# Stores of copies moved back in one queue, last output stores moved to another, and a finer wait ahead of matmuls

## The chip, the cores and the metric

The kernel runs on all 8 cores of one Trainium2 chip; each core computes one of the 8 sequences of the batch with the same program, and the cores exchange nothing. The metric is device time in microseconds (us) of the slowest core. A core has TensorE (PE, matmuls; PEld is its weight load), VectorE (DVE), ScalarE (ACT), GpSimd (POOL) and SyncE (SP). DMAs are issued from the instruction streams of POOL and SP here (and three small ones from ACT); an issue stands in its stream like any instruction, so a wait ahead of it holds up all that stands behind it.

## The reference, cut to what matters

```python
h = h + 0.5 * swiglu(rms_norm(h, ffn1_norm), w_gate1, w_up1, w_down1)
u = rms_norm(h, mix_norm) @ w_in              # q, k, v and 512 pool channels
a = window_attention(q, k, v, sink)           # +-128 tokens, rotary on 16 of 64 dims
p = multiscale_pool(pc, pool_w, pool_scale)   # windows 2, 4, 8, 16
h = h + concat([a, p], -1) @ w_out
h = h + 0.5 * swiglu(rms_norm(h, ffn2_norm), w_gate2, w_up2, w_down2)
out = rms_norm(h, final_norm)                 # (8, 4096, 1024) float32
```

The model width is 1024, the hidden width of each SwiGLU 2816. All weights come in float32 and are used as bfloat16.

## The kernel before, in words

**Tiles and passes.** A core's 4096 tokens are 32 tiles of 128 (`t`). The two SwiGLUs run in 16 passes over groups of 4 tiles (the first pass has 5, the last 4 of the first SwiGLU 3). `PASSES` alternates them: pass 0 and 1 are of the first SwiGLU, then 2, 4, 6, ... of the second and 3, 5, 7, ... of the first, so that a group's attention and pooling (the mid section) are hosted inside a later pass. A pass has 22 chunks of 128 hidden columns. For each chunk PE does a "gate" and an "up" of 8 matmuls (L603) from the weights in `WGU` (4 buffers, 512 KB each in bfloat16), ACT takes tanh of the gate (L734), DVE makes `SG` (L820) and the product `HID` (L825). After each of four blocks of 5 or 6 chunks come the "downs" (L615, weights in `WD`): one for each tile and half of the width, added to the residual `H` by DVE (L837). The downs of a block stand behind the first chunk of the next block; only those of the last block of the last pass have nothing between them and their own last "up".

**The order.** `order()` writes one list of steps, and each engine's program walks this list and takes its own. Inside a pass the PE units (gate, up, down) are numbered, and every other step is given a place as a number x among them: it comes ahead of unit x. So the number sets the order within each engine's stream and no time.

**Weights.** When a weight is first used, POOL loads it from the float32 input with a cast (`WGU<-wgu` L952, `WD<-wd` L960), and SP stores the bfloat16 result to a scratch copy in HBM (`keep_gu` L1097, `keep_wd` L1108); later passes load the copy by SP (`WGU<-wgu1b` or `wgu2b` L1079, `WD<-wd1b` or `wd2b` L1092). A load of `WGU` waits until PE is done with the chunk four before it. Tables `gu0`, `gu1`, `wd0`, `wd1` say in which pass each weight's copy is made. Some copies of the second SwiGLU's weights are made while a pass of the first runs: they pass through the buffers `XS` (two sides). `through_in` is POOL's cast load into `XS` (L1033), which waits for the store of the copy two before it (`through_written`, same side); `through_out` is SP's store out of `XS` (L1101 waits for the load's landing, L1103 issues). There are 5 such copies in pass 1, 13 in pass 3 and 7 in pass 5, and none anywhere else. In `order()` the load stands at x, evenly spaced over the pass, and the store at x + 3.76 (`lag`). `XS` also takes rows of x ahead of the first norm of later tiles.

**Norms.** For each tile ACT (or, for tile 1 of the first norm alone, DVE, L844) sums squares (`sq`), POOL makes the reciprocal root in two instructions (`rstd`, L1037 and L1040), ACT scales (`xn`, L749), PE transposes ("flip", L626), DVE multiplies by the gain into `XNT` (L853).

**The end.** After a tile's last down comes its `sq`, `rstd`, then DVE's `final` (L927, 1024 columns), then the `store` of 512 KB by POOL (L1059). POOL's program ends with waits for all stores; then every engine runs a DRAIN (L376) and they meet in a barrier, with which the span ends.

Of the kernel before, what the change touches and what calls it, by code (L numbers as in the profile page):

```python
# [10 lines left out]
ALU = mybir.AluOpType  # L11
# [3 lines left out]
D = 1024  # L15
DFF = 2816
NT = 32
NCH = 22
BLOCKS = [list(range(0, 6)), list(range(6, 12)), list(range(12, 17)), list(range(17, 22))]
HS = 9  # L20
# [39 lines left out]
def block_of(t):  # L60
# [9 lines left out]
    "wd1": (1, 3, 5, 4),  # L70
    "win": (55.59, 7.41),
    "wout": (0.41, 2.84),
    "lag": 3.76,
    "tables": 84.93,
    "pool": 94.01,
    "gfin": 27.35,
# [136 lines left out]
def order():  # L213
# [4 lines left out]
    yield ("sq", 0, 0)  # L218
    yield ("rstd", 0, 0)
    yield ("xn", 0, 0)  # L220
    yield ("flip", 0, 0)
    yield ("sq", 1, 0)
    yield ("sq", 2, 0)
    yield ("rstd", 1, 0)
    yield ("xn", 1, 0)
    yield ("flip", 1, 0)
    yield ("rstd", 2, 0)
    yield ("xn", 2, 0)
    yield ("flip", 2, 0)
# [9 lines left out]
    for s in range(NPASS):  # L239
# [26 lines left out]
        through = [j for j, item in enumerate(THROUGH) if item[0] == s]  # L266
        for i, j in enumerate(through):
            x = AT["through"][0] + (len(fills) - AT["through"][1]) * i / len(through)
            places += [(x, ("through_in", j)), (x + AT["lag"], ("through_out", j))]

        p = hosted(s)
        if p is not None:
# [42 lines left out]
def build_program():  # L315
# [60 lines left out]
    with ExitStack() as es:  # L376
# [74 lines left out]
        edge_in, halo_set, mean_step, pooled = sem("edge_in"), sem("halo_set"), sem("mean_step"), sem("pooled")  # L451
        sink_set, least_done, exp_done = sem("sink_set"), sem("least_done"), sem("exp_done")
        rden_done, prob_done = sem("rden_done"), sem("prob_done")
        final_done = sem("final_done")


        def bank(*key):
# [5 lines left out]
        def free(*key):  # L463
            return psum_free[turn[key][0]], turn[key][1] + 1
# [119 lines left out]
        def tensor_program(e):  # L584
            e.wait_ge(id_in, 16)
            for s in STEPS:
# [19 lines left out]
                elif kind == "down":  # L606
# [2 lines left out]
                    li = tiles.index(t)  # L609
                    if li == 0 and nh == 0:  # L610
                        e.wait_ge(*wd_ready(ps * 4 + b))
                        e.wait_ge(*free(*last_up(gu_number(ps, BLOCKS[b][-1]))))
                    e.wait_ge(*turns_before(*s))
                    for ci, c in enumerate(BLOCKS[b]):
                        i = e.matmul(out=PS[bank(*s)][:], lhsT=HID[:, hid_slot(ps, c), li * 128:(li + 1) * 128],  # L615
                                     rhs=WD[:, ci, nh * 512:(nh + 1) * 512], start=(ci == 0),
                                     stop=(ci == len(BLOCKS[b]) - 1))
# [191 lines left out]
        def vector_program(e):  # L809

            terms = 0
            for s in STEPS:
# [93 lines left out]
                elif kind == "scale_pool":  # L906
                    e.wait_ge(small_in, 32)
                    e.tensor_scalar(out=SC[:, :, 384], in0=SINK[:], scalar1=-1.0, scalar2=None,
                                    op0=ALU.mult).then_inc(sink_set, 1)
                    e.wait_ge(sink_set, 1)  # L910
                    e.wait_ge(pool_in, 16)
                    for g in range(4):
                        i = e.tensor_scalar(out=WPOOL[:, g, :], in0=WPOOL[:, g, :], scalar1=PSCALE[:, g:g + 1],
                                            scalar2=1.0 / (4 << g), op0=ALU.mult, op1=ALU.mult)
                    i.then_inc(pool_scaled, 1)
                elif kind == "out":
                    _, t, nh = s
                    h = H[:, t % HS, nh * 512:(nh + 1) * 512]
                    e.wait_ge(*free("down", first_pass_of(t), 3, t, nh))
                    e.wait_ge(*full(*s))  # L920
                    e.tensor_tensor(out=h, in0=PS[bank(*s)][:], in1=h, op=ALU.add).then_inc(psum_free[bank(*s)], 1)
                elif kind == "final":
                    t = s[1]
                    if t == 0:
                        e.wait_ge(gain_in, 16)
                    e.wait_ge(rooted, nth("rstd", t, 3))
                    e.scalar_tensor_tensor(out=H[:, t % HS, :], in0=H[:, t % HS, :], scalar=RS[:, 3, t:t + 1],  # L927
                                           in1=GFIN[:], op0=ALU.mult, op1=ALU.mult).then_inc(final_done, 1)

        def pool_program(e):  # L930

# [9 lines left out]
            for s in STEPS:  # L941
# [109 lines left out]
                elif kind == "load_h" and s[1] >= 5:  # L1051
                    t = s[1]
                    if t >= HS:
                        e.wait_ge(out_stored[t % HS], 16 * (t // HS))
                    e.dma_start(out=H[:, t % HS, :], in_=x_d[t * 128:(t + 1) * 128, :]).then_inc(h_in[t % HS], 16)
                elif kind == "store":
                    t = s[1]
                    e.wait_ge(final_done, nth("final", t))
                    e.dma_start(out=out_d[t * 128:(t + 1) * 128, :], in_=H[:, t % HS, :]).then_inc(out_stored[t % HS], 16)  # L1059
            for slot in range(HS):  # L1060
                e.wait_ge(out_stored[slot], 16 * len(range(slot, NT, HS)))

        def sync_program(e):

# [4 lines left out]
            for s in STEPS:  # L1069
# [34 lines left out]
                elif kind == "keep_wd":  # L1104
# [2 lines left out]
                    e.wait_ge(*wd_ready(n))  # L1107
                    e.dma_start(out=wd_b[PASSES[n // 4][0]][chunks[0] * 128:(chunks[-1] + 1) * 128, :].rearrange("(c p) n -> p c n", p=128),  # L1108
                                in_=WD[:, 0:len(chunks), :]).then_inc(wd_kept, 16)
                elif kind == "load_const" and s[1] == 3:  # L1110
                    e.dma_start(out=COS[:], in_=cos_d).then_inc(tables_in, 16)
                    e.dma_start(out=SIN[:], in_=sin_d).then_inc(tables_in, 16)
                elif kind == "load_const" and s[1] == 4:
                    e.dma_start(out=GFIN[:], in_=gfin_d).then_inc(gain_in, 16)

        block = E(nc.Block())

# [101 lines left out]
```

## Time and profile before

| | |
|---|---|
| median of the timed runs | 2339.85 us (2 runs: 2334.44 and 2345.26) |
| the profiled execution's own time | 2334.07 us |
| its span, slowest core (core 0) | 2332.3 us |
| spans of the 8 cores | 2306.4 to 2332.3 us |
| PE busy | 2259.3 us, 97% |
| DVE busy | 1363.9 us, 58% |
| ACT busy | 794.1 us, 34% |
| POOL busy | 467.0 us, 20% |
| chain of work that ended last | PE 89%, DMA 6%, issue 1%, ACT 1%, DVE 1%, POOL 1% |
| most idle time of L603 (core 0) | DMA `WGU<-wgu` 13.0 us, DMA `WGU<-wgu1b` 11.5 us |

The profile is of one execution. The page is of the slowest core; the trace has all eight. The span runs from the first to the last instruction, and the execution's time is 1.8 us over it. Idle time of an engine counts only where something waits for it. A line number is that of the kernel before.

### The profile page before, as it was taken

The page shows a single profiled execution, that of the slowest core. Times are in us where ns is not written, and L with a number is a line of the kernel's source. Part 1 is how long each engine was busy: PE and PEld are TensorE (multiplying, and loading weights), DVE is VectorE, ACT ScalarE, POOL GpSimd, SP SyncE. Part 2 cuts the span into 40 slices and gives each one's busy share as a digit, 9 for nine tenths or more (in the row PEclk, how much of TensorE's full clock was granted, in tenths as well). Part 3 has the DMA queues.
Part 4 walks back from the last instruction along what each step waited for, and adds up shares of the span by engine and source line. Part 5 has one row for each costly group of instructions (what it writes and reads, how often), then busy time and mean ns, then how long its engine had stood idle before and what let it go on. Part 6 is the DMA issues. An engine that isn't in the chain of part 4 may idle for free.

```text
span 2332.3 us, 40503 instructions; the slowest of 8 cores (2306.4 to 2332.3 us)
## 1 busy us (share of the span) xinstructions
PE 2259.3 (97%) x12980; PEld 1127.8 (48%) x12980; DVE 1363.9 (58%) x2355; ACT 794.1 (34%) x1532; POOL 467.0 (20%) x825
## 2 busy tenths in 40 slices
PE   5999999999999999999999999999999999999996
PEld 3564544445444445445444445444454455554443
DVE  3455665466654666556754576645765467666644
ACT  2123542234422344124541144312443135444311
POOL 2122331232311222002210031101320013213101
PEclk9999999999999999999999999999999999999998
DMA  8999987888777944545335453355524453333452
GB/s 164 188 177 212 219 173 159 148 240 231 170 209 170 289 141 138 178 155 181 111 120 177 145 181 105 120 166 167 177 95 148 151 197 124 128 118 113 138 165 100
DMA packets 131995, 378.34 MB, mean 162 GB/s; under 512 B 12352, under 2 KB 12864, under 8 KB 131792
## 3 DMA queue, kind: packets, MB, share of 16 engines
q1 hardware_dynamic: 92624, 260.08, 34.0%
q0 software_dynamic: 38736, 115.65, 25.4%
q8 instruction: 113, 1.85, 0.3%
q14 instruction: 90, 0.74, 0.1%
q10 hardware_dynamic: 432, 0.02, 0.0%
HBM read 396.94 MB, written 51.38 MB: 192 GB/s over the span
## 4 chain that ended last, share of the span: by engine, by line
PE 89%; DMA 6%; issue 1%; ACT 1%; DVE 1%; POOL 1%; SPq 0%; DVEq 0%; ACTq 0%; POOLq 0%
PE ps L603 47%; PE ps L615 25%; PE ps L714 5%; PE ps L639 3%; PE ps L644 2%; DMA WGU<-wgu1b 2%; DMA WGU<-wgu 2%; PE ps L679 2%; PE ps L626 2%; PE ps L667 1%; PE ps L691 1%; DMA XS<-wgu 1%; DMA WD<-wd 1%; ACT JUNK L741 0%; PE ps L656 0%
## 5 line engine op out<-in xcount | busy, mean ns | idle before, releaser
L603 PE MATMUL ps<-XNT,WGU 128*128 128x512 bf16 (+2 forms) x5984 | 1270.9, 368 | 28.9 <-DMA WGU<-wgu 13.0
L603 PEld LDWEIGHTS ps<-XNT,WGU 128*128 128x128 bf16 x5984 | 575.9, 98 | 642.3 <-issue 58.8
L615 PE MATMUL ps<-WD,HID 128*128 128x512 bf16 x2816 | 638.7, 379 | 3.0 <-DMA WD<-wd 2.0
L734 ACT ACTIVATE TH<-ps 128x512 f32<-128x512 f32 (+1 forms) x374 | 213.3, 570 | 1015.9 <-PE ps L603 1015.9
L820 DVE SCALAR_TENSOR_TENSOR SG<-TH,ps 128x512 bf16<-128x512 f32 (+1 forms) x374 | 244.6, 654 | 416.2 <-ACT TH L734 415.4
L837 DVE SCALAR_TENSOR_TENSOR H<-ps,H 128x512 f32<-128x512 f32 x512 | 348.9, 689 | 201.2 <-PE ps L615 199.0
L615 PEld LDWEIGHTS ps<-WD,HID 128*128 128x128 bf16 x2816 | 269.9, 98 | 326.3 <-issue 15.8
L825 DVE TENSOR_TENSOR HID<-ps,SG 128x512 bf16<-128x512 f32 (+1 forms) x374 | 247.0, 660 | 147.1 <-PE ps L603 121.4
L1037 POOL TENSOR_SCALAR SS<-SS 128x1 f32<-128x1 f32 x128 | 39.1, 306 | 1069.8 <-ACT JUNK L741 1063.9
L791 ACT ACTIVATE P<-SC,NM 128x385 bf16<-128x385 f32 (+1 forms) x256 | 153.6, 603 | 91.7 <-DVE NM L893 90.7
L888 DVE SCALAR_TENSOR_TENSOR SC<-ps,MASK 128x384 f32<-128x384 f32 (+1 forms) x256 | 128.1, 542 | 47.6 <-PE ps L667 47.2
L741 ACT ACTIVATE JUNK<-H 128x1024 bf16<-128x1024 f32 x104 | 109.1, 1049 | 89.2 <-DVE H L837 80.6
L893 DVE TENSOR_REDUCE NM<-SC 128x2 f32<-128x770 f32 (+1 forms) x128 | 120.3, 940 | 13.6 <-DVE SC L888 0.5
L796 ACT ACTIVATE PT<-ps 128x1024 bf16<-128x1024 bf16 x94 | 94.4, 1022 | 96.4 <-PE ps L679 96.2
L714 PE MATMUL ps<-WOUT,MIXT 128*128 128x512 bf16 x512 | 120.1, 379 | 1.1 <-ACT MIXT L801 1.1
L853 DVE TENSOR_TENSOR XNT<-ps,GFM 128x1024 bf16<-128x1024 bf16 x64 | 78.0, 1219 | 57.9 <-PE ps L626 57.9
L749 ACT ACTIVATE XN<-H,RS 128x1024 bf16<-128x1024 f32 x73 | 83.7, 1147 | 73.8 <-POOL RS L1040 73.6
L952 POOL DMA_DIRECT2D WGU<-wgu x70 | 39.0, 558 | 289.8 <-PE ps L603 246.5
L639 PE MATMUL ps<-WIN,XNTB 128*128 128x480 bf16 (+1 forms) x512 | 94.0, 327 | 0.0
L626 PE MATMUL ps<-IDB,XN 128*128 128x128 bf16 x768 | 60.6, 224 | 19.6 <-ACT XN L749 19.5
L1040 POOL TENSOR_TENSOR RS<-SS,POWER 128x1 f32<-128x1 f32 x128 | 75.0, 586 | 19.0 <-POOL SS L1037 0.8
L714 PEld LDWEIGHTS ps<-WOUT,MIXT 128*128 128x128 bf16 x512 | 49.0, 98 | 60.6 <-issue 3.8
(75 smaller groups left out, 1237.9 us busy)
## 6 DMA issues: line engine op xcount, KB each, us to landing
WGU<-wgu2b SPq DMA_DIRECT2D x146, 512.0 KB, 3.8
WGU<-wgu1b SPq DMA_DIRECT2D x136, 512.0 KB, 4.5
WGU<-wgu POOLq DMA_DIRECT2D x70, 512.0 KB, 9.3
WD<-wd2b SPq DMA_DIRECT2D x69, 512.0 KB, 4.6
WD<-wd1b SPq DMA_DIRECT2D x61, 512.0 KB, 5.0
out<-H POOLq DMA_DIRECT2D x32, 512.0 KB, 5.8
WD<-wd POOLq DMA_DIRECT2D x30, 512.0 KB, 10.2
H<-x POOLq DMA_DIRECT2D x27, 512.0 KB, 7.5
```

The source lines that it names most:

```text
L603: i = e.matmul(out=PS[bank(*s)][:, 0:nn], lhsT=w[:, 0 if kind == "gate" else 1, k, :], rhs=XNT[ps % 2][:, k, o:o + nn], start=(k == 0), st ...
L615: i = e.matmul(out=PS[bank(*s)][:], lhsT=HID[:, hid_slot(ps, c), li * 128:(li + 1) * 128], rhs=WD[:, ci, nh * 512:(nh + 1) * 512], start=( ...
L639: i = e.matmul(out=PS[bank(*s)][:, 0:nn], lhsT=XNTB[:, t % 2, k, :], rhs=WIN[:, k, o:o + nn], start=(k == 0), stop=(k == 7))
L714: i = e.matmul(out=PS[bank(*s)][:], lhsT=MIXT[:, t % 2, c, :], rhs=WOUT[:, c, nh * 512:(nh + 1) * 512], start=(c == 0), stop=(c == 7))
L734: e.activation(out=TH[:, k % 2, 0:nn], in_=PS[bank(*s)][:, 0:nn], func=AF.Tanh, scale=0.5).then_inc(tanh_done, 1)
L741: e.activation(out=JUNK[:], in_=rows(t, use), func=AF.Square, scale=1.0 / 32.0, accum_out=SS[:, use, t:t + 1]).then_inc(summed, 1)
L791: e.activation(out=P[:, h, 384 - n:385], in_=SC[:, h, 384 - n:385], func=AF.Exp, scale=-1.0, bias=NM[:, t % 2, h:h + 1], accum_out=DEN[:, ...
L820: e.scalar_tensor_tensor(out=SG[:, k % 2, 0:nn], in0=TH[:, k % 2, 0:nn], scalar=1.0, in1=PS[bank(*g)][:, 0:nn], op0=ALU.add, op1=ALU.mult) ...
L825: e.tensor_tensor(out=HID[:, hid_slot(ps, c), o:o + nn], in0=PS[bank(*s)][:, 0:nn], in1=SG[:, k % 2, 0:nn], op=ALU.mult).then_inc(psum_fre ...
L837: e.scalar_tensor_tensor(out=h, in0=PS[bank(*s)][:], scalar=0.25, in1=h, op0=ALU.mult, op1=ALU.add).then_inc(psum_free[bank(*s)], 1)
L888: e.scalar_tensor_tensor(out=SC[:, h, 384 - n:384], in0=PS[bank(*s, kv)][:, 0:n], scalar=-0.125, in1=MASK[:, m0:m0 + n], op0=ALU.mult, op1 ...
L893: e.tensor_reduce(out=NM[:, t % 2, c:8:4], in_=SC[:, c:8:4, 384 - n:385], axis=AX.X, op=ALU.min).then_inc(least_done, 1)
```

## The change

It makes four edits. (1) In a pass with n copies, a copy's store stands at x + min(12, 2 d - 4.5) instead of x + 3.76, where d is the spacing of the loads, (number of units - 10.79) / n: that is x + 12 in passes 1 and 5, and x + 5.5 in pass 3. (2) At the start, the square of tile 1 (DVE) goes ahead of the flip of tile 0, and the square of tile 2 (ACT) behind the `xn` of tile 1. (3) The downs of a block wait for `HID` of all but the block's last chunk, and only the first down's last matmul waits for that one. (4) The stores of the last 4 tiles are issued by SP instead of POOL, and the last tile's `final` and store are done in two halves of 512 columns; SP waits for these five stores at its end, POOL for the 28 others.

```diff
-    "lag": 3.76,
@@ order(), the start
     yield ("xn", 0, 0)
+    yield ("sq", 1, 0)
     yield ("flip", 0, 0)
-    yield ("sq", 1, 0)
-    yield ("sq", 2, 0)
     yield ("rstd", 1, 0)
     yield ("xn", 1, 0)
     yield ("flip", 1, 0)
+    yield ("sq", 2, 0)
     yield ("rstd", 2, 0)
@@ order(), the copies
             x = AT["through"][0] + (len(fills) - AT["through"][1]) * i / len(through)
-            places += [(x, ("through_in", j)), (x + AT["lag"], ("through_out", j))]
+            behind = min(12.0, 2 * (len(fills) - AT["through"][1]) / len(through) - 4.5)
+            places += [(x, ("through_in", j)), (x + behind, ("through_out", j))]
@@ tensor_program, the downs
-                        e.wait_ge(*free(*last_up(gu_number(ps, BLOCKS[b][-1]))))
+                        e.wait_ge(*free(*last_up(gu_number(ps, BLOCKS[b][-2]))))
                     e.wait_ge(*turns_before(*s))
                     for ci, c in enumerate(BLOCKS[b]):
+                        if li == 0 and nh == 0 and c == BLOCKS[b][-1]:
+                            e.wait_ge(*free(*last_up(gu_number(ps, c))))
@@ vector_program, final
+                    if t == NT - 1:
+                        for cols in (slice(0, 512), slice(512, 1024)):
+                            e.scalar_tensor_tensor(out=H[:, t % HS, cols], in0=H[:, t % HS, cols], scalar=RS[:, 3, t:t + 1],
+                                                   in1=GFIN[:, cols], op0=ALU.mult, op1=ALU.mult).then_inc(final_done, 1)
@@ pool_program
-                elif kind == "store":
+                elif kind == "store" and s[1] < NT - 4:
...
-                e.wait_ge(out_stored[slot], 16 * len(range(slot, NT, HS)))
+                e.wait_ge(out_stored[slot], 16 * len(range(slot, NT - 4, HS)))
@@ sync_program
+                elif kind == "store" and s[1] >= NT - 4:
+                    t = s[1]
+                    for part, cols in enumerate((slice(0, 512), slice(512, 1024)) if t == NT - 1 else (slice(0, D),)):
+                        e.wait_ge(final_done, nth("final", t) + part)
+                        e.dma_start(out=out_d[t * 128:(t + 1) * 128, cols],
+                                    in_=H[:, t % HS, cols]).then_inc(last_stored, 16)
...
+            e.wait_ge(last_stored, 16 * 5)
```

Three places show how streams change. The first is SP's stream at the start of pass 1. `WGU<-wgu1b` and `WD<-wd1b` are the next weight loads, `wgu1b<-WGU` a keep, `wgu2b<-XS` the store of the first copy. Before:

```order
16 L1079 DMA WGU<-wgu1b 128x2048 [waits psum3_full,gu2_kept,gu0_kept]
17 L1103 DMA wgu2b<-XS 128x2048 [waits through0_in]
18 L1092 DMA WD<-wd1b 128x2x1024 [waits psum1_full,wd_kept]
19 L1079 DMA WGU<-wgu1b 128x2048 [waits psum3_full,gu3_kept,gu1_kept]
20 L1092 DMA WD<-wd1b 128x2x1024
21 L1097 DMA wgu1b<-WGU 128x2048 [waits gu1_cast]
22 L1092 DMA WD<-wd1b 128x2x1024
23 L1079 DMA WGU<-wgu1b 128x2048 [waits psum1_full,gu0_kept]
```

And in the changed kernel (its line numbers are 7 higher here):

```order
16 L1086 DMA WGU<-wgu1b 128x2048 [waits psum3_full,gu2_kept,gu0_kept]
17 L1099 DMA WD<-wd1b 128x2x1024 [waits psum1_full,wd_kept]
18 L1086 DMA WGU<-wgu1b 128x2048 [waits psum3_full,gu3_kept,gu1_kept]
19 L1099 DMA WD<-wd1b 128x2x1024
20 L1104 DMA wgu1b<-WGU 128x2048 [waits gu1_cast]
21 L1099 DMA WD<-wd1b 128x2x1024
22 L1110 DMA wgu2b<-XS 128x2048 [waits through0_in]
23 L1086 DMA WGU<-wgu1b 128x2048 [waits psum1_full,gu0_kept]
```

The store of the first copy has gone behind five transfers, two of `WGU` and `WD` weights among them that PE will need.

The second is SP's stream in pass 3, from the first copies to the end of the first block. Before:

```order
53 L1103 DMA wgu2b<-XS 128x2048 [waits through1_in]
54 L1092 DMA WD<-wd1b 128x2x1024 [waits psum1_full]
55 L1079 DMA WGU<-wgu1b 128x2048 [waits psum3_full]
56 L1092 DMA WD<-wd1b 128x2x1024
57 L1103 DMA wgu2b<-XS 128x2048 [waits through0_in]
58 L1079 DMA WGU<-wgu1b 128x2048 [waits psum1_full,gu0_kept]
59 L1092 DMA WD<-wd1b 128x2x1024
60 L1079 DMA WGU<-wgu1b 128x2048 [waits psum3_full,gu1_kept]
```

In the changed kernel:

```order
53 L1099 DMA WD<-wd1b 128x2x1024 [waits psum1_full]
54 L1110 DMA wgu2b<-XS 128x2048 [waits through1_in]
55 L1086 DMA WGU<-wgu1b 128x2048 [waits psum3_full]
56 L1099 DMA WD<-wd1b 128x2x1024
57 L1086 DMA WGU<-wgu1b 128x2048 [waits psum1_full,gu0_kept]
58 L1099 DMA WD<-wd1b 128x2x1024
59 L1110 DMA wgu2b<-XS 128x2048 [waits through0_in]
60 L1086 DMA WGU<-wgu1b 128x2048 [waits psum3_full,gu1_kept]
```

The second store of the pass has gone behind one load of `WGU` and one of `WD`. The third place is further on in the same pass, at the second to last block, where the store of the first part of `WD`'s copy stands. Before:

```order
86 L1079 DMA WGU<-wgu1b 128x2048 [waits psum1_full,gu2_kept]
87 L1103 DMA wd2b<-XS 128x2x1024 [waits through1_in]
88 L1079 DMA WGU<-wgu1b 128x2048 [waits psum3_full,gu3_kept]
89 L1097 DMA wgu1b<-WGU 128x2048 [waits gu1_cast]
90 L1103 DMA wd2b<-XS 128x2x1024 [waits through0_in]
```

In the changed kernel:

```order
85 L1086 DMA WGU<-wgu1b 128x2048 [waits psum1_full,gu2_kept]
86 L1086 DMA WGU<-wgu1b 128x2048 [waits psum3_full,gu3_kept]
87 L1104 DMA wgu1b<-WGU 128x2048 [waits gu1_cast]
88 L1110 DMA wd2b<-XS 128x2x1024 [waits through1_in]
89 L1110 DMA wd2b<-XS 128x2x1024 [waits through0_in]
```

That store has gone behind a load that waits for PE and behind a keep.

## Rows read from the trace of the kernel before

**Rows 1.** Spans and mean granted clock of cores.

```profile
core 0: 2332.3 us, clock 0.992
...
core 3: 2306.4 us, clock 0.996
...
core 5: 2332.1 us, clock 0.993
```

**Rows 2.** The page's part 1: busy us, share of the span, instructions.

```profile
PE 2259.3 (97%) x12980; PEld 1127.8 (48%) x12980; DVE 1363.9 (58%) x2355; ACT 794.1 (34%) x1532; POOL 467.0 (20%) x825
```

**Rows 3.** Waits of PE, core 0: engine line <- waited for: us, times, longest.

```profile
PE ps L603 <- DMA WGU<-wgu1b: 11.5, 4, 4.9
```

**Rows 4.** Waits of PE, core 3.

```profile
PE ps L603 <- DMA WGU<-wgu1b: 1.9, 2, 1.0
```

**Rows 5.** Timeline of SP, core 5: start, us, what; pass 1, then pass 3's load.

```profile
196.79 0.32 SPq L1103 DMA_DIRECT2D wgu2b<-XS  x1
...
197.88 0.70 SPq L1079 DMA_DIRECT2D WGU<-wgu1b  x1
...
503.37 0.86 SPq L1079 DMA_DIRECT2D WGU<-wgu1b  x1
```

**Rows 6.** Timeline of DVE, core 5, the ends of the two ups waited for.

```profile
193.56 0.69 DVE L825 TENSOR_TENSOR HID<-ps,SG 128x512 bf16<-128x512 f32 x1 [0.17 <-DVE SG L820]
...
500.48 0.69 DVE L825 TENSOR_TENSOR HID<-ps,SG 128x512 bf16<-128x512 f32 x1 [2.14 <-PE ps L603]
```

**Rows 7.** Timeline of PE, core 5; in brackets idle before and what ended it.

```profile
211.61 1.89 PE L603 MATMUL ps<-XNT,WGU 128*128 128x512 bf16 x8 [1.97 <-DMA WGU<-wgu1b]
...
517.03 5.30 PE L603 MATMUL ps<-XNT,WGU 128*128 128x512 bf16 x16 [4.35 <-DMA WGU<-wgu1b]
```

**Rows 8.** Window, core 5: busy us of engines, then PEclk, DMA share, GB/s.

```profile
518.00:521.40 3.40, 3.40 (x10) 1.18 (x8) 0.68 (x2) 0.60 (x1) 0.00 (x0) 0.50 1.02 269
```

**Rows 9.** Timelines of the start, core 0 (SP's own first).

```profile
9.51 0.80 SPq L1068 DMA_DIRECT2D H<-x  x2
...
13.99 1.22 DVE L844 SCALAR_TENSOR_TENSOR HID<-H 128x1024 bf16<-128x1024 f32 x1
...
18.49 1.04 ACT L741 ACTIVATE JUNK<-H 128x1024 bf16<-128x1024 f32 x1
...
21.31 2.72 PE L603 MATMUL ps<-XNT,WGU 128*128 128x384 bf16 x8 [1.57 <-DVE XNT L853]
...
28.63 21.57 PE L603 MATMUL ps<-XNT,WGU 128*128 128x256 bf16 x158 [2.06 <-DVE XNT L853]
```

**Rows 10.** Timeline of the end, core 0.

```profile
2307.09 8.79 PE L615 MATMUL ps<-WD,HID 128*128 128x512 bf16 x40 [1.05 <-DVE HID L825]
...
2319.47 0.57 POOL L1040 TENSOR_TENSOR RS<-SS,POWER 128x1 f32<-128x1 f32 x1
...
2320.15 1.28 DVE L927 SCALAR_TENSOR_TENSOR H<-H,RS,GFIN 128x1024 f32<-128x1024 f32 x1 [0.92 <-POOL RS L1040]
2321.99 0.53 POOL L1059 DMA_DIRECT2D out<-H  x1 [1.37 <-DVE H L927]
```

**Rows 11.** Line L376, core 0: duration ns min/median/max, first and last start.

```profile
L376 SPq DRAIN  x1: 131/131/131, 2293.7 to 2293.7; - x1
...
L376 POOLq DRAIN  x1: 6924/6924/6924, 2325.2 to 2325.2; - x1
```

**Rows 12.** Landing times of the last 8 output stores, issued by POOL, core 0.

```profile
DMA to landing us min/median/max: 2.9/3.2/7.5
```

**Rows 13.** Landing times of all 25 stores of L1103, issued by SP, core 0.

```profile
DMA to landing us min/median/max: 2.8/8.0/18.0
```

**Rows 14.** Timelines of SP and POOL in pass 3, core 0.

```profile
617.30 11.12 SPq L1103 DMA_DIRECT2D wd2b<-XS  x2
...
619.41 0.77 POOL L1033 DMA_DIRECT2D XS<-wd  x1
627.05 0.54 POOL L1037 TENSOR_SCALAR SS<-SS 128x1 f32<-128x1 f32 x1 [6.88 <-ACT JUNK L741]
```

More of the change, by code:

```diff
@@ L453, in build_program @@
         rden_done, prob_done = sem("rden_done"), sem("prob_done")
-        final_done = sem("final_done")
+        final_done, last_stored = sem("final_done"), sem("last_stored")
         def bank(*key):
@@ L926, in vector_program @@
                     e.wait_ge(rooted, nth("rstd", t, 3))
-                    e.scalar_tensor_tensor(out=H[:, t % HS, :], in0=H[:, t % HS, :], scalar=RS[:, 3, t:t + 1],
-                                           in1=GFIN[:], op0=ALU.mult, op1=ALU.mult).then_inc(final_done, 1)
+                    if t == NT - 1:
+                        for cols in (slice(0, 512), slice(512, 1024)):
+                            e.scalar_tensor_tensor(out=H[:, t % HS, cols], in0=H[:, t % HS, cols], scalar=RS[:, 3, t:t + 1],
+                                                   in1=GFIN[:, cols], op0=ALU.mult, op1=ALU.mult).then_inc(final_done, 1)
+                    else:
+                        e.scalar_tensor_tensor(out=H[:, t % HS, :], in0=H[:, t % HS, :], scalar=RS[:, 3, t:t + 1],
+                                               in1=GFIN[:], op0=ALU.mult, op1=ALU.mult).then_inc(final_done, 1)
         def pool_program(e):
```

## The prediction, made before the changed kernel ran

> **What bounds the kernel now.** I read the spans of the cores first: 2306.4 us on core 3, 2332.1 and 2332.3 on cores 5 and 0, with the same program [rows 1]. The time is that of the slowest core, so the question is what cores 0 and 5 have that core 3 has not. Next the busy time: PE is busy 97% of the span [rows 2], so there are some 73 us to win at most, and they can only be PE's idle time and what follows PE's last matmul. Then PE's waits. Loads of the bfloat16 copies, `WGU<-wgu1b`, hold PE up for 11.5 us in four stalls on core 0 [rows 3] and for 1.9 us on core 3 [rows 4]. The timeline of SP shows why two of them come about: SP issues the store of a passing copy at 196.79 and a weight load only behind it, at 197.88; in pass 3 likewise, with the load at 503.37 [rows 5], although DVE had begun the product for which that load's release was due at 193.56 and 500.48 [rows 6]. SP had stood at the store, waiting for the copy to land in `XS`. PE then waits 1.97 and 4.35 us for those two loads [rows 7]. Last, the end: PE is long done, and the span is closed by POOL's DRAIN of 6.92 us, begun at 2325.2 once the last store had landed, while SP's took 0.13 us [rows 11].
>
> I take the sum on core 5, since cores 0 and 5 are level and core 0 has more to win.
>
> **First stall, pass 1.** The store goes behind the load [the first order listing]. The load can be issued when the up is done, some 0.3 us behind 193.56, so near 193.9 instead of 197.88: 4.0 us earlier. It took until 211.61 for PE to have it, 13.7 us. With the same transit it is there at 207.6; PE wanted it at 211.61 - 1.97 = 209.6. The stall goes: **2.0 us**. Two `WD` parts and a keep also go out earlier, off the path. Bounds: 0, if the load lands no earlier because it now shares the DMA engines with the cast load; 2.0.
>
> **Second stall, pass 3.** The load moves from 503.37 to about 500.8, 2.6 us earlier. Transit was 517.03 - 503.37 = 13.7 us, so it is there at 514.4, and PE wanted it at 512.7. The stall shrinks from 4.35 to 1.8: **2.6 us**, bounds 0 and 4.4. The stall has a price beyond itself: from 518.0 to 521.4 the granted clock was 0.50, that is 1.2 instead of 2.4 GHz, with PE busy throughout [rows 8]. Half of 3.4 us is lost there. After the stall of 1.97 us, 8 matmuls took 1.89 us; after that of 4.35, 16 took 5.30 [rows 7]; so the short stall brought no such stretch and I take the shortened one to bring none: **1.7 us**, bounds 0 and 1.7. The other stalls on `WGU<-wgu1b` follow loads that SP had issued on time, and stay.
>
> **The other 23 stores.** They only move back in SP's stream, where they wait for nothing any more. What waits for them is POOL's cast load of the copy two later. That is free as long as POOL has nothing urgent behind it: see the rival.
>
> **The start.** DVE's square of tile 1 ran at 13.99, behind the flip of tile 0; its rows were there when SP issued on at 9.51 [rows 9], so it now runs at about 9.6 and is over ahead of that flip's work on DVE. ACT scales tile 1 right behind tile 0 and squares tile 2 then. With the durations of the trace laid out in the new order, the first gate starts near 19.2 instead of 21.31, but tiles 3 and 4 gain little (the square of tile 3 at 18.49 comes at most 0.9 earlier, as its rows are issued at 9.51 in both), and PE reaches the second column group at about 27.2 instead of 28.63 [rows 9]. I take **1.4 us**; bounds 0 (weights that land at the old time) and 2.1.
>
> **The finer wait.** It can act only where nothing stands between the last up and the downs, at 2307.09, where PE idled 1.05 us for `HID` [rows 10]. Four of five matmuls of the first down now run in that gap. At 8.79/40 = 0.22 us each they take 0.9 us: **0.9 us**, and everything behind moves up by it, since the tail starts from PE. Bounds 0.8 and 1.05. The one extra wait in each other block is met long before; nothing is queued behind it.
>
> **The end.** POOL's last instruction is then the root of tile 31, done at 2319.47 + 0.57 = 2320.0, and 2319.2 with the 0.9. Its DRAIN, if it keeps its 6.92 us, ends at 2326.1; barrier and rest take 0.2 as now (2332.3 - 2325.2 - 6.9). SP's side: the final begins at 2320.15 - 0.9 = 2319.3, in two halves of 1.3 us at least and 2.6 at most, so its second half is done at 2320.6 to 2321.9; issue 0.3; landing 2.9 to 7.5 [rows 12]; DRAIN 0.13: 2323.9 to 2329.8. With the median of 3.2 it is 2324.3 to 2325.5, under POOL's 2326.1. So the span ends at 2326.3, 6.0 earlier, of which 5.1 beyond the finer wait: **5.1 us**, bounds 1.6 (slow landing) and 7 (POOL's DRAIN shrinks too, then SP ends it). The cover of the last store is POOL's DRAIN: gone, the store costs its landing.
>
> On the DRAIN the Trainium skill speaks against this term. "VectorE: DVE Perf Modes", section "The DRAIN you can't avoid", puts the DRAINs around a kernel at about 12 ns on all five engines; by that nothing would be hidden and the term would be near 0. POOL's row says 6924 ns [rows 11], and the row decides.
>
> **Sum.** 2.0 + 2.6 + 1.7 + 1.4 + 0.9 + 5.1 = 13.7 us. The profiled execution took 2334.07 us; less 13.7 is 2320.4. The median of the two timed runs stands 5.8 us above the profiled one, so a median of new runs will likely stand a little above its sum as well; I add 2.6, nearly half of it: **2323 us**.
>
> **Rivals.** (a) *The loads land no earlier.* In the stretch of the second stall the DMA engines are busy at a share of 1.02 [rows 8]: the transit of 13.7 us is queueing, and an earlier issue may just queue longer. For it: that share. Against: a transfer in a queue still keeps its place, and the store that would have gone ahead now goes behind. Start, wait and end give 7.4 us: 2334.1 - 7.4 + 2.6 = 2329 us. The Trainium skill, "DMA: Bandwidth & Descriptors", section "Issuing engines are not separate DMA queues", says that DMAs of all issuing engines run on the same 16 DMA engines and interleave; that is this rival's case. Chance 0.2.
>
> (b) *The end is not hidden.* If POOL's DRAIN is bound to something that comes last anyway, the 5.1 go: 2328 us. For it: it alone of the five is so long, and I do not see what it does. Against: it has one length and stands on POOL's own stream. Chance 0.08.
>
> (c) *Slower: POOL stuck behind late stores.* At 619.41 POOL issues a cast load that waits for the store two before; the third order listing shows that store behind a load and a keep, which SP had passed at 617.30 [rows 14]. With the median landing of 8.0 us [rows 13] it is there at 625.3, and POOL's next work, the root that PE's transposes wait for, comes at 627.05 [rows 14]: 1.7 us to spare. With the longest, 18.0, POOL is 8.3 us late, and PE with it, and 1.7 us more by the clock: 10 us. It decides once landings in passes 3 and 5 go over 9.7 us behind a moved store. Three such places make 30 us: 2323 + 30 = 2353 us; two make 2343, still slower than before. Against: ten or so such places have 2 us or more to spare, the idle in front of 627.05 being 6.88. Chance 0.08.
>
> (d) *The stores' new places cost elsewhere.* Of each copy 512 KB of store move into another stretch. If this adds a stall as in [rows 7] for the one removed, the forecast falls back by 2.0 to 6.0 us, to 2325 to 2329. This lies in the forecast's own range.
>
> **Chances.** Forecast, 2312 to 2330: 0.64; (a) 0.2; (b) 0.08; (c) 0.08. 2% is 47 us, about what a measurement of this kernel can tell from no change; all cases but a heap of (c) lie within it: faster 0.01, within 0.98, slower 0.01. The range: below, the upper bounds (1.8 for the second stall, 0.7 at the start, 1.9 at the end, 0.15 at the wait) from 2320.4 give 2315.8, and a luckier execution some us less: 2311. Above, (a) and (b) on the 2339.85 median: 2339.85 - 7.4 is 2332.5, and some of (c): 2337.
>
> **What would show it.** SP: no wait at the line of the passing store, and the two loads issued 0.3 us behind their release. PE: no stall near 210, one under 2.5 us near 511, full clock behind it. The first gate near 19, the second column group near 27. PE's last downs start without an idle microsecond. POOL's DRAIN starts with the last root, still 6.9 us long, and ends behind SP's last store. What would make it wrong: POOL idle for `wgu2b<-XS` with PE idle right behind it, new stalls of PE in passes 3 and 5, or a span that goes on long after POOL's DRAIN.

## The result and the profile after

The changed kernel takes 2329.37 us in the median (2327.23 to 2569.68, 22 runs), the kernel before 2335.28 us beside it (2332.22 to 2766.46, 21 runs). The ratio is 0.9977, 95% interval 0.9966 to 0.9988: 5.4 us faster by the ratio, with 2.8 to 7.9 by its interval, where the sum of the prediction promised 13.7; the measured median stands 6.4 us above the predicted 2323. It is a gain, and about a ninth of what counts as a change of 2%. The sum missed by 8.3 us and the forecast by 6.4 only, mainly because the forecast put 2.6 us on top of the profiled execution's time, and the median of the kernel before stands just 1.2 us above it. The upper ends of the runs come from disturbed executions, which the ratios leave out.

The spans of the cores, changed kernel, from the list of cores:

```profile
core 0: 2326.4 us, clock 0.993
...
core 5: 2327.7 us, clock 0.991
```

Beside [rows 1], core 0 is 5.9 us shorter, core 5 only 4.4. Its clock went from 0.993 to 0.991: PE worked longer at half speed than before.

**The end came as forecast.** All instructions of line L376 in the changed kernel, core 5 (duration in ns, then the start in us):

```profile
L376 PEldq DRAIN  x1: 3400/3400/3400, 2313.3 to 2313.3; - x1
L376 ACTq DRAIN  x1: 1134/1134/1134, 2318.6 to 2318.6; - x1
L376 POOLq DRAIN  x1: 6674/6674/6674, 2320.8 to 2320.8; - x1
L376 DVEq DRAIN  x1: 1399/1399/1399, 2321.0 to 2321.0; - x1
L376 SPq DRAIN  x1: 7/7/7, 2324.6 to 2324.6; - x1
```

And what comes ahead of them, from the timeline of the same core:

```profile
2307.64 9.04 PE L617 MATMUL ps<-WD,HID 128*128 128x512 bf16 x40
...
2315.52 7.23 SPq L1121 DMA_DIRECT2D out<-H  x5
...
2320.25 0.57 POOL L1047 TENSOR_TENSOR RS<-SS,POWER 128x1 f32<-128x1 f32 x1
2320.93 1.42 DVE L931 SCALAR_TENSOR_TENSOR H<-H,RS,GFIN 128x512 f32<-128x512 f32 x2 [0.92 <-POOL RS L1047]
```

POOL's DRAIN begins with the end of its last root, at 2320.8, and is over at 2327.5, 3 us behind SP's, whose start at 2324.6 is the landing of the last store. The landings of these five stores, core 0:

```profile
DMA to landing us min/median/max: 2.0/2.6/3.0
```

From PE's last matmul to the end of the span it was 16.5 us on all eight cores before (on core 0 from 2307.09 + 8.79, some 2315.9 in [rows 10], to 2332.3) and is 11.0 us on all eight cores now. POOL's DRAIN is 0.25 us shorter than the 6.92 us of before.

**The middle gave it back.** PE's waits on core 5, changed kernel (us in total, times, longest):

```profile
PE ps L603 <- DMA WGU<-wgu: 14.2, 4, 8.2
...
PE ps L703 <- DMA WOUT<-wout: 6.7, 1, 6.7
...
PE ps L603 <- DMA WGU<-wgu1b: 5.0, 2, 4.2
```

The stall near 212 is gone, as forecast. In its place there is one that the kernel before has not: PE stands 6.7 us for `WOUT`, the weight of the output projection, in whose fold with `WPOOL` (L703) the pooling weights are taken in. The timelines of PE on core 5, first the kernel before at this place, then the changed one there and at the second stall:

```profile
230.59 0.61 PE L626 MATMUL ps<-IDB,XN 128*128 128x128 bf16 x8 [0.47 <-ACT XN L749]
231.30 0.81 PE L701 MATMUL ps<-WOUT,WPOOL 128*128 128x512 bf16 x3
```

```profile
229.04 0.61 PE L628 MATMUL ps<-IDB,XN 128*128 128x128 bf16 x8 [0.47 <-ACT XN L751]
236.31 1.44 PE L703 MATMUL ps<-WOUT,WPOOL 128*128 128x512 bf16 x3 [6.66 <-DMA WOUT<-wout]
...
522.35 6.02 PE L603 MATMUL ps<-XNT,WGU 128*128 128x512 bf16 x16 [4.21 <-DMA WGU<-wgu1b]
```

PE arrives at the fold 1.5 us earlier than before (229.04 against 230.59) and can begin it 5.0 us later. That makes the stall: 1.5 us for the earlier arrival, 1.0 because the part of `WOUT` is issued later, 4.1 because it takes longer to land (below). The second stall is 4.21 us where it was 4.35 [rows 7]. The granted clock was at half for 6.8 us from within each of the two stalls, where [rows 8] had it for 3.4 us at the second one alone. Windows of both (same columns as there):

```profile
233.70:240.50 6.80, 4.19 (x10) 1.53 (x11) 0.40 (x3) 1.58 (x3) 0.21 (x1) 0.50 0.98 252
...
520.40:527.20 6.80, 4.86 (x12) 1.75 (x13) 2.18 (x10) 0.60 (x1) 0.00 (x0) 0.50 0.98 344
```

PE worked 4.86 of the 6.8 us in the second window, against 3.40 before, and the 16 matmuls behind the stall took 6.02 us instead of 5.30.

SP's timeline says why the stalls are there, or half of it. Changed kernel, core 5, pass 1 and pass 3:

```profile
195.47 0.32 SPq L1086 DMA_DIRECT2D WGU<-wgu1b  x1
...
209.37 0.32 SPq L1086 DMA_DIRECT2D WGU<-wgu1b  x1
214.27 0.32 SPq L1104 DMA_DIRECT2D wgu1b<-WGU  x1
215.43 0.32 SPq L1086 DMA_DIRECT2D WGU<-wgu1b  x1
224.85 0.32 SPq L1104 DMA_DIRECT2D wgu1b<-WGU  x1
...
230.09 0.32 SPq L1110 DMA_DIRECT2D wgu2b<-XS  x1
...
505.97 0.32 SPq L1086 DMA_DIRECT2D WGU<-wgu1b  x1
```

DVE beside it, the start of the product behind the up that the last load of these waits for ([rows 6] has it at 500.48 for the kernel before):

```profile
505.94 0.69 DVE L827 TENSOR_TENSOR HID<-ps,SG 128x512 bf16<-128x512 f32 x1 [2.14 <-PE ps L603]
```

Kernel before, core 5, pass 1:

```profile
208.80 0.32 SPq L1079 DMA_DIRECT2D WGU<-wgu1b  x1
209.29 0.32 SPq L1097 DMA_DIRECT2D wgu1b<-WGU  x1
226.15 0.32 SPq L1103 DMA_DIRECT2D wgu2b<-XS  x1
226.62 0.61 SPq L1079 DMA_DIRECT2D WGU<-wgu1b  x1
227.32 0.78 SPq L1097 DMA_DIRECT2D wgu1b<-WGU  x1
```

Before, SP stood from 209.6 to 226.15 at the pass's second store, and sent nothing in that time. The changed kernel has that store later in its list, and sends a weight load at 215.43 (chunk 31's, which PE does not want before about 250; before it went at 226.62) and two keeps in the same stretch (the first only shifted, from 209.29). The last `WOUT` part was issued at 217.0 by POOL in the changed kernel and at 216.0 in the one before, with the DMA engines busy at a share of 0.99 from 216 to 236 and 1.01 from 216 to 231. It landed after 19.1 us instead of 15.0. The same split shows on all eight cores of every trace but that of the run below that sends `WOUT` at other times: with the second store at its old place (seven traces) that part took 12.1 to 15.4 us to land, and with it at its new place (four traces) 16.4 to 19.8 us. In pass 3 the load for chunk 72 went out at 505.97, 0.03 us behind the start of DVE's product, as forecast; before it was 2.9 us behind it (503.37 against 500.48). It took 15.8 us to land where it had taken 12.6, both counted from the end of the issue, so nothing was left of the earlier issue.

**The whole as a ledger.** PE runs the same 12980 matmuls in the same order on both kernels, so the start of the n-th can be set beside that of the n-th before. Ahead (−) or behind (+) in us, with the cause as I read it from the stalls between; each core is one execution of each kernel, and a difference of one row need not be due to an edit. The two cores are slow in both executions. Others are not: by their spans core 3 is 9.2 us and core 6 15.8 us longer, and core 7 21.0 us shorter, because which cores are slow changes from one execution to the next.

| up to matmul (time) | core 0 | core 5 | between |
|---|---|---|---|
| 400 (89) | −1.2 | +1.7 | start, other gates |
| 1200 (220) | −3.7 | −1.6 | first stall gone |
| 1600 (284) | +2.7 | +7.1 | stall for `WOUT` (4.2 and 6.7), half clock |
| 2800 (515) | +5.4 | +5.5 | longer stalls near 423 and 458 on core 0 |
| 3600 (648) | +3.0 | +6.0 | second stall and its half clock |
| 4400 (811) | +0.4 | +2.3 | stalls near 807 gone (1.7 and 2.5), near 768 smaller |
| 12800 (2276) | +0.5 | +2.0 | nothing |
| the last | −0.5 | +1.1 | finer wait, 1.0 |
| end of span | −5.9 | −4.4 | end, 5.5 |

### The profile page after: what moved, and what is told of

It reads as the page before. It is cut to its first block, busy times and chain, and to the rows that moved or that the text cites. A ratio compares the mean times of both kernels' runs of the same rounds, so it can differ in the third digit from the quotient of the medians.

```text
span 2327.7 us, 40571 instructions; the slowest of 8 cores (2306.6 to 2327.7 us)
## 1 busy us (share of the span) xinstructions
PE 2263.3 (97%) x12980; PEld 1128.9 (48%) x12980; DVE 1362.7 (59%) x2356; ACT 794.3 (34%) x1532; POOL 464.0 (20%) x821
## 4 chain that ended last, share of the span: by engine, by line
PE 92%; DMA 5%; issue 1%; ACT 1%; DVE 1%; POOL 0%; DVEq 0%; POOLq 0%; ACTq 0%; SPq 0%
PE ps L603 49%; PE ps L617 26%; PE ps L716 5%; PE ps L641 4%; PE ps L646 2%; DMA WGU<-wgu 2%; PE ps L681 2%; PE ps L628 2%; PE ps L669 1%; PE ps L693 1%; DMA WOUT<-wout 1%; DMA WD<-wd 1%; DMA WGU<-wgu1b 1%; DMA H<-x 1%; PE ps L658 0%
```

## The experiments

Each kernel ran beside the kernel before on one chip. The first four share a chip (kernel before there: 2326.19 at the lowest, 2329.05 median of 29 runs), the next four another (2332.95 lowest, 2335.12 median of 10 runs), the last two a third (2334.21 lowest, 2335.13 median of 8 runs).

**The end alone.** The kernel before with the finer wait, the last stores by SP and the halved last `final`; the stores at x + 3.76 and the start as before.

> The kernel before with the edits of the end alone: the finer wait of the downs, the last four stores by SP, the last one in two halves. Copies and start as before. Theory A (the end paid in full and the rest of the change next to nothing): from PE's last matmul to the end of the span 11.0 us instead of 16.5, one idle microsecond less ahead of the last downs, so 6.2 us less on every core, 2329 us against 2335; that is about the whole gain of the changed kernel. Rival B (all edits paid and the whole is masked by chance): the same 6 us here, but then the copies alone or the start alone must show 2 us or more as well. If this run shows less than 4 us, the end is not what made the changed kernel faster.

By its times the gain is not shown: the ratio is 1.0007, with an interval of 0.997 to 1.0044. Of the eight runs in it five took 2320.7 to 2324.1 us, the lowest 5.5 us under the lowest of the kernel before, and three 2341.2 to 2346.5, with a mean granted clock of 0.982 to 0.984 on two to four cores where none of the five has less than 0.993. So I go by the profile. DRAINs of its slowest core:

```profile
L375 POOLq DRAIN  x1: 6674/6674/6674, 2312.2 to 2312.2; - x1
...
L375 SPq DRAIN  x1: 7/7/7, 2316.0 to 2316.0; - x1
```

From the last matmul to the end of the span it is 11.0 us here too, on all eight cores, against 16.5 in the three traces that have the old end. So by the traces this edit alone carries 5.5 us behind the last matmul, and up to 1 us ahead of it, which is as much as the whole change gains.

**The moved stores alone.** The kernel before with the new places of `through_out`, nothing else.

> The kernel before with the moved stores of the copies alone. Theory A: the stall of PE near 212 goes (2 to 4 us), a new one for WOUT of 3 to 5 us stands near 234, the one near 518 stays at 3.5 to 4.5 us although its load is issued 3 us earlier; in all between 1 us faster and 2 us slower than before. Rival B: the two stalls removed are kept as gain, 4 to 6 us faster. Rival C: the stores cost in pass 5 or behind it, slower by over 2 us with stalls past 750.

Median 2329.85 us, ratio 1.0006 (0.9996 to 1.0015): nothing gained. PE's waits on its slowest core:

```profile
PE ps L604 <- DMA WGU<-wgu1b: 4.3, 1, 4.3
PE ps L702 <- DMA WOUT<-wout: 3.5, 1, 3.5
```

The four stalls of [rows 3] have become one, the second, on this core, and the 3.5 us for `WOUT` are new (2.0 to 3.5 on the eight cores; 0.6 at most before). The moved stores are what brings it, and by the ratio the edit as a whole saves nothing.

**The start alone.**

> The kernel before with the new order of the start alone. Theory A: PE reaches the first gate 2.5 us and the second column group 1.5 to 2 us earlier, but the stall near 60 grows by as much, since the DMA engines are busy throughout from 40 us on: 0 to 0.6 us faster. Rival B: the lead is carried through, 1.5 to 2 us faster.

Median 2327.22 us, ratio 0.9982 (0.996 to 1.0004): 4 us faster by the ratio, 1.8 by the medians, and by the interval anything from 1 us slower to 9 faster. The times do not decide between the two theories. PE on the slowest core:

```profile
18.62 2.72 PE L603 MATMUL ps<-XNT,WGU 128*128 128x384 bf16 x8 [1.48 <-DVE XNT L853]
...
26.97 25.06 PE L603 MATMUL ps<-XNT,WGU 128*128 128x256 bf16 x176 [2.18 <-DVE XNT L853]
59.96 6.50 PE L603 MATMUL ps<-XNT,WGU 128*128 128x384 bf16 x32 [7.93 <-DMA WGU<-wgu]
```

PE begins 2.7 us earlier than in [rows 9] and has its second column group 1.7 us earlier, but the chunk for which it waits near 60 comes when its load comes: 59.96 here, 59.93 on core 0 of the kernel before. Over the eight cores that wait ends at 55.4 to 60.2 here, and at 56.1 to 60.6 in the kernel before. The change itself shows the same on core 0, with two rows:

```profile
26.64 23.64 PE L603 MATMUL ps<-XNT,WGU 128*128 128x256 bf16 x176 [2.18 <-DVE XNT L855]
59.41 6.63 PE L603 MATMUL ps<-XNT,WGU 128*128 128x384 bf16 x32 [9.13 <-DMA WGU<-wgu]
```

**One store put back.** If SP's stand at the second store is what kept the DMA engines free for `WOUT`, then giving back that stand, and that alone, should take away the new stall. The changed kernel with:

```diff
             behind = min(12.0, 2 * (len(fills) - AT["through"][1]) / len(through) - 4.5)
+            if j == 1:
+                behind = 3.76
```

> The changed kernel, but the second passing store of pass 1 stands where it stood before (3.76 units behind its load). Then SP stands at it until the copy lands near 228, and the weight load of chunk 31 (needed near 250) and a keep are issued behind it, as before the change. Theory A (the last load of WOUT lands late because SP, no longer held at that store, sends transfers that nobody needs yet): WOUT's last load lands within 14.5 us of its issue instead of 17 to 19, the stall near 234 shrinks from 3.4 to 6.7 us to under 2, and the run is 2 to 4 us faster than the changed kernel (2325.5 to 2327.5). Rival B (the stall at WOUT is there only because PE arrives earlier by the stall it lost at 212): the load lands as late as in the changed kernel and the time stays at 2329.

The fastest two of its six runs took 2316.77 and 2317.94 us, too few for a ratio, and its trace has no stall over 0.7 us for `WOUT`. With so few runs it was run once more, beside the changed kernel itself.

> The changed kernel once more, so that the next ones are compared with it on one chip. As on record: some 5 to 6 us faster than before, a stall of 3 to 7 us for WOUT near 234 and one of 3.5 to 4.5 us near 520.

> The changed kernel with the second passing store of pass 1 at its old place, once more, beside the changed kernel. Theory A (the new stall at WOUT comes from transfers that SP sends early): 5 to 8 us faster than the changed kernel in the same comparison, 10 to 13 us faster than before, no stall over 1 us near 234. Rival B (the gain seen in one comparison was the chip's): within 2 us of the changed kernel.

The changed kernel gave 2328.52 us (ratio 0.9976, 0.9964 to 0.9988, as in the first measurement), with stalls for `WOUT` of 3.2 to 6.6 us on its cores. With the store put back: 2323.18 us, ratio 0.9949 (0.9934 to 0.9964), 5.3 us faster than the changed kernel. The last `WOUT` part flies 13.1 to 14.7 us instead of 17.0 to 19.5. I had expected no stall over 1 us there; on four cores 1.6 to 2.4 us are left, where that part goes out at 214 to 216; on the other four, where it goes out by 211, none is left. SP's timeline in the first of these two runs, core 0, shows the stand back in place:

```profile
209.37 0.32 SPq L1088 DMA_DIRECT2D WGU<-wgu1b  x1
210.70 0.32 SPq L1106 DMA_DIRECT2D wgu1b<-WGU  x1
224.12 0.32 SPq L1112 DMA_DIRECT2D wgu2b<-XS  x1
224.59 0.33 SPq L1088 DMA_DIRECT2D WGU<-wgu1b  x1
```

So the theory holds for this stall: the wait at the store had been a throttle on SP's prefetch. PE's earlier arrival, the rival, is no more than the 1.5 us of above: the flight itself changes with the store. The second stall stayed at 3.1 to 4.5 us on the four slow cores, the flight of its load at 15 to 16 us.

**The copies out of the busy stretch.** For the second stall, the load's flight is to be shortened, not its issue moved. With the store put back as above:

```diff
+            if s == 3 and i > 0:
+                x, behind = 20 + 4.0 * (i - 1), 4.0
             places += [(x, ("through_in", j)), (x + behind, ("through_out", j))]
```

In pass 3 all copies but the first then begin at x = 20, behind the stretch near 505 to 520.

> The kernel of the run above (second store of pass 1 back), and in pass 3 all copies but the first begin at unit 20 instead of 8.8, four units apart, each store four units behind its load. So between about 500 and 522 no copy is loaded or stored but the first. Theory A (the stall near 513 to 520 is queueing of the DMA engines, and the copies' loads and stores are part of the queue): the load of chunk 72's weights needs 11 to 12.5 us instead of 15 to 16 from issue to landing, the stall falls from 3 to 4 us to under 1 with full clock behind it, 4 to 6 us faster than the run above, unless a new wait of POOL for a store shows later in pass 3. Rival B (the queue there is made by the H loads, output stores and WD parts alone): flight and stall stay, same time as the run above.

2317.76 us (2315.64 to 2320.61), ratio 0.9928 (0.9913 to 0.9943): 17 us faster than the kernel before, and the best ratio of all. The load of chunk 72 lands after 5.7 to 8.0 us, well under the 11 to 12.5 expected. No stall is left at it on core 5:

```profile
507.16 3.63 PE L607 MATMUL ps<-XNT,WGU 128*128 128x512 bf16 x16
...
511.07 3.62 PE L607 MATMUL ps<-XNT,WGU 128*128 128x512 bf16 x16
```

What made the flight short was not a lower busy share: in 499.4 to 507.3, while that load flew, it was 0.98, with no copy under way, and 0.98 from 505 to 521 in the changed kernel too. But the same share moved more bytes, 317 GB/s (last number) against 253 there:

```profile
499.40:507.30 7.90, 7.90 (x39) 3.11 (x38) 7.35 (x13) 4.75 (x12) 1.87 (x5) 1.00 0.98 317
```

The edit has a price that I had allowed for only as a wait of POOL: near 611 to 628 PE now waits 0.4 to 2.2 us for ACT's `PT` (L697), where it was 0.7 at most in every kernel without this edit. What makes `PT` late is not shown.

**The same on the changed kernel, without the store put back**, to have this edit by itself.

> The changed kernel with one edit in pass 3 alone: its copies but the first stand at x = 20 + 4 (i - 1), with the store 4 behind, so that no cast load of a copy runs while the load of chunk 72 is under way near 506 to 520. The second store of pass 1 stays where the change has put it. My theory (the load of chunk 72 goes out on time in the changed kernel and is late only because its flight grew to 15 us on full DMA engines): that flight falls under 9 us, the stall of 3.7 to 4.2 us and the half clock behind it go, 5 to 7 us faster than the changed kernel, while the stall at the fold on WOUT near 230 stays at 3 to 7 us. Rival (flight long for another reason, the neighbours in SP's own queue): the flight stays over 12 us and the time within 1.5 us of the changed kernel.

2324.22 us, ratio 0.9958 (0.9941 to 0.9975), 4.3 us faster than the changed kernel by the medians (each beside a kernel before of 2335.1). The flight is 5.7 to 9.7 us, the stall near 515 is gone on all cores, and PE stands for `WOUT` as in the changed kernel (2.2 to 5.9 us on the eight cores):

```profile
233.18 0.81 PE L705 MATMUL ps<-WOUT,WPOOL 128*128 128x512 bf16 x3 [3.70 <-DMA WOUT<-wout]
```

4.3 us is a little less than the 5 to 7 expected. The two repairs add up as well as the intervals can tell: 5.3 and 4.3 us alone, 10.8 together. The rival, that the neighbours in SP's own queue make the flight long, falls as far as these are weight loads, which are all still there. The edit moved two things together, the copies' cast loads by POOL (on core 5 of the changed kernel at 497.80 and 503.59) and their stores by SP (at 510.33 and 520.07), and no run tells which of them made the flight long.

**`WOUT` sent earlier.** What is left for `WOUT` in the best kernel (up to 3.3 us) might go if its eight loads stood ahead of POOL's wait for a keep: their spacing in the list 2.3 instead of 2.84.

> The run with the copies of pass 3 moved out of its first part, and the WOUT loads of POOL closer together (spacing 2.3 instead of 2.84), so that all of them stand ahead of POOL's wait for the first keep of pass 1's third block. What is left there is a stall of PE of 1.6 to 3.3 us near 234 for the last WOUT part. My theory (that part is issued late, since POOL waits some 11 us for a keep, and then flies 14 us): it is issued by about 206 instead of 216, lands before 228, and the stall goes: 1.5 to 3 us faster than the run without it, 2315 to 2316. Rival (the DMA engines are full there, so that whatever is sent earlier makes something else late): the part lands in time, but a weight load (WGU or WD) near 205 to 230 lands later and PE stalls by 1 to 4 us for that one: the time stays within 1 us.

2325.79 us, ratio 0.9959 (0.9945 to 0.9973): 8 us slower than without. The last part landed in time, between 212 and 220, and the stall for `WOUT` is gone. Two others came. PE on core 3:

```profile
215.70 2.66 PE L607 MATMUL ps<-XNT,WGU 128*128 128x512 bf16 x8 [1.97 <-DMA WGU<-wgu]
...
233.71 1.01 PE L632 MATMUL ps<-IDB,XN 128*128 128x128 bf16 x8 [3.19 <-ACT XN L755]
```

The first is the rival's: a weight load that now stands behind more of the `WOUT` loads lands later (after 18.1 us on this core, 14.4 on core 3 of the run without), and PE stands 1.5 to 3.4 us for it on cores 1, 3, 4 and 5. The second neither theory had named. POOL's timeline on core 3:

```profile
213.48 0.54 POOL L963 DMA_DIRECT2D WGU<-wgu  x1 [15.06 <-PE ps L607]
...
228.21 0.54 POOL L963 DMA_DIRECT2D WGU<-wgu  x1 [13.67 <-DMA wgu1b<-WGU]
...
231.28 0.22 POOL L1048 TENSOR_SCALAR SS<-SS 128x1 f32<-128x1 f32 x1
```

POOL stood until 228.21 at a load that waits for a keep, and behind it in its stream stood the root (L1048) that ACT needs for `XN` and PE for its transposes: 3.2 us of PE's time at 233.71 on this core, 1.4 to 6.0 on the eight. That keep was issued at 215.52 and landed 12.2 us later, where the one at this place in the changed kernel, issued at 214.27 on core 5, took 7.7. Which transfer slowed it I have not shown. For this stall POOL's one stream was the limit: what stands in it behind a wait for a keep comes late.

**How far the end can go.** To see what ends the span now: the kernel with the store put back, and the last tile's root left out (the tile is scaled with the root of the tile ahead of it, so its output rows differ from the reference's).

> The kernel with the second store of pass 1 back, and the reciprocal root of the last tile left out: the last tile is scaled with the root of the tile before, so POOL's last instruction comes some 2.2 us sooner. Theory A (POOL's DRAIN begins with POOL's last instruction, keeps its length of 6.7 us and sets the end): DRAIN begins about 2.2 us earlier in relation to PE's last matmul, the stretch from there to the end of the span falls from 11.0 us to about 8.8 us. Rival B (the DRAIN ends a set time behind the last output, whoever issues it): the stretch falls by 0.9 us at most, by the root that DVE no longer waits for, and the DRAIN changes its length.

```profile
L378 POOLq DRAIN  x1: 6674/6674/6674, 2316.8 to 2316.8; - x1
...
L378 SPq DRAIN  x1: 7/7/7, 2322.4 to 2322.4; - x1
```

POOL's DRAIN begins 2.2 us earlier against the last matmul, keeps its 6674 ns and still ends last: the tail is 8.8 us instead of 11.0, on all eight cores. It also ends 1.0 us behind SP's DRAIN now, where it ended 2.9 us behind it with the root in place, so it is not tied to the last output by a set time. The median, 2324.01 us (ratio 0.9947, 0.9927 to 0.9967), does not tell this from 2323.18; a gain of 2 us is under what three rounds resolve.

## Why the prediction was wrong, step by step

The sign, the comparison by 2% and the range (2311 to 2337) held; the size did not. The sum promised 13.7 us and 5.4 came.

- **The end (5.1) and the finer wait (0.9): right, with their mechanism.** 5.5 and 1.0 by the ledger. The DRAIN of POOL starts with its last instruction and lasts 6.7 us, and SP's last store is covered by it. Of the 0.4 us above the 5.1, 0.25 is the DRAIN, which came out at 6674 ns instead of 6924. The Trainium skill puts the DRAINs around a kernel at about 12 ns ("VectorE: DVE Perf Modes", section "The DRAIN you can't avoid"); at the end of this kernel POOL's 6674 ns and PE's 3400 ns are far from that, and only SP's 7 ns is of its order.
- **First stall (2.0): the stall went, the gain did not stay.** The load went out at 195.47 and landed after 13.8 us, with the transit of 13.7 that the prediction took. The ledger has 2.5 to 3.3 us gained between matmuls 400 and 1200, and 6.4 to 8.6 lost by 1600. The step that failed is the one that costed the rest of the moved stores at nothing ("they only move back in SP's stream, where they wait for nothing any more"). It looked at who waits for the stores, and not at what else SP would send in the time in which it had stood. Rival (d) had the size, 2.0 to 6.0 us, and a single sentence, with no place and no name; its place was in the trace: SP idle from 209.6 to 226.15, and the last part of `WOUT` landing at 231.1, 0.2 us ahead of its use at 231.30.
- **Second stall (2.6) and its clock (1.7): nothing on core 5.** On core 5, on which the sum was made, the ledger has 0.5 us lost here instead of 4.3 gained; on core 0 2.4 gained. The load did go out early, with the product for which it was due. The step "with the same transit" failed: 15.8 us instead of 12.6, counted from the end of the issue. This is rival (a), which had the right argument and 0.2 of the chance. My reason against it, that a transfer keeps its place in a queue, gave no protection: SP's own loads of `WGU` did land in the order of their issue there (512.9, 522.1, 529.3 and 531.8 us on core 5), and the flight grew all the same. The clock's term went with it and turned: half clock for 6.8 us where it was 3.4, and 0.7 us more for the same 16 matmuls. That rival (a) named 2329 us, which came, is in part luck: it has both stalls kept and the start gained, and the runs show the first stall gone and paid for at `WOUT`, a stretch of half clock there that no term had, and no gain of the start that lasts. The Trainium skill's rule that transfers issued by all engines run on the same DMA engines and interleave ("DMA: Bandwidth & Descriptors", section "Issuing engines are not separate DMA queues") agrees with the traces both ways: SP's early transfers lengthened the flight of a `WOUT` part that POOL had issued, and taking the copies, which POOL loads and SP stores, out of the stretch brought the flight of SP's load from 15 us to 8 and less.
- **The start (1.4): the instructions moved as forecast, and no trace shows the time kept.** First gate at 18.68 (forecast 19.2), second group at 26.64 (27.2), and 0.5 us left at 59.41 on core 0, since the load awaited there came no earlier; on core 5 the same wait ended 1.0 us later than before. "Bounds 0 (weights that land at the old time)" was the value to take, with [rows 9] followed to the next wait for a DMA.
- **Rival (c): did not come.** POOL did wait more for these stores, on core 5 48.9 us in nine waits for those of `wgu2b` where it had been 30.3 in four, the longest 13.5 us (12.9 before). No stall of PE followed any of them there.
- **Not forecast:** on cores 0 and 5 the stalls near 807 (1.7 and 2.5 us) went and those near 768 (1.2 and 1.4) shrank to 0.9 and 0.8, with the small ones around them 2.6 and 3.7 us by the ledger. They come and go: the end alone, with the old places of the stores, has 1.0 us or less near 768 on its slow cores, and the moved stores alone have one of 1.3 us. So I can't put them down to an edit; this stays open.

## What to carry to other kernels

A wait that holds up an issuing queue is also a throttle: before taking it away, list what the queue will send in the freed time, and which transfer lands just in time in that stretch, on any queue. Where the DMA engines are full, a load that goes out 3 us earlier may land when it did; what helped is moving bulk copies out of the stretch, 4.3 us for one edit of two lines. And a gain ahead of a wait for a DMA is kept only if the DMA comes earlier too, as the start showed here, while one behind the last matmul counts whole.

## What the runs showed of the hardware

- POOL's DRAIN at the end took 6.67 to 6.92 us in every kernel here, PE's 3.3 to 3.4, DVE's 1.3 to 1.5, ACT's 1.13 and SP's 0.007 to 0.13. They are not alike: PE's, ACT's and DVE's begin while the last work of their engine still runs and end within 0.06 us of its end (PE's on core 5 of the changed kernel at 2313.3 + 3.4, its last matmul at 2307.64 + 9.04), so their length costs nothing. POOL's alone runs on for 6.6 us or more behind its engine's last instruction, in all 96 core traces. With the last root gone, it kept the end at 8.8 us behind the last matmul.
- The busy share of the DMA engines told neither their rate nor a transfer's time. At 0.98 to 1.02 they moved 164 to 344 GB/s in the windows taken on core 5, the least (164 and 187) with `WOUT` parts on their way. For loads of 512 KB issued by SP there, at a share of 0.98, it was 7.5 and 8.2 us in the kernel with the copies moved (issued at 503.26 and 499.07) and 16.1 to 18.5 us in the changed kernel (505.97 to 513.94). What differed was what else was under way, the copies of pass 3 among it.
